# Down-projections with four input pairs as seven products, and up-projection input sums kept in DRAM between loops

**Profile.** The page is one execution under the profiler, slowest core; times in us unless marked ns, Lnnn a source line. Parts: engine busy times, 40 slices in busy tenths (PEclk is TensorE's granted clock), DMA queues, the critical chain, the costliest instruction groups (busy, mean ns, idle before and its releaser), DMA issues.

```text
span 2528.4 us, 32741 instructions
## 1 busy us (share of the span) xinstructions
PE 2509.3 (99%) x11904; PEld 2111.7 (84%) x11904; DVE 1796.1 (71%) x2081; ACT 1316.6 (52%) x1769; POOL 409.8 (16%) x287
## 2 busy tenths in 40 slices
PE   9999999999999999999999999999999999999998
PEld 7889888888888888888889988888888888888887
DVE  5556554555788988899656766565669788978874
ACT  5445454444555544555545554455556545654653
POOL 1001100112212211212002301031132211221110
PEclk9999999999999999999999999999999999999999
DMA  7645556575656556655656655465565565556564
GB/s 244 202 146 152 170 169 191 191 237 180 199 192 203 194 193 208 196 201 195 231 176 186 182 149 158 146 218 174 160 194 194 194 203 183 198 194 214 177 220 155
DMA packets 251124, 478.31 MB, mean 189 GB/s; under 512 B 15152, under 2 KB 38368, under 8 KB 249840
## 3 DMA queue, kind: packets, MB, share of 16 engines
q1 hardware_dynamic: 248416, 464.20, 57.5%
q0 software_dynamic: 2256, 12.13, 1.4%
q10 hardware_dynamic: 320, 0.20, 0.0%
HBM read 474.36 MB, written 2.12 MB: 188 GB/s over the span
## 4 chain that ended last, share of the span: by engine, by line
PE 94%; DVE 2%; issue 1%; ACT 1%; POOL 0%; DMA 0%; ACTq 0%; POOLq 0%; DVEq 0%
PE acc L1536 75%; PE acc L1562 6%; PE unit L1562 4%; PE unit L1590 3%; PE psO L1562 2%; PE psS L1562 2%; PE psO L1761 1%; ACT w_hi L1268 1%; PE psS L1656 0%; DVE w_lo L1883 0%; DVE x_sb L2080 0%; PE unit L1656 0%; ACT p L1410 0%; DVE stat L2117 0%; PE psS L1727 0%
## 5 line engine op out<-in xcount | busy, mean ns | idle before, releaser
L1883 DVE TENSOR_TENSOR w_lo<-w_raw,w_hi 128x1024 fp32r<-128x1024 f32 (+6 forms) x592 | 716.6, 1221 | 480.0 <-ACT w_hi L1268 474.8
L1268 ACT ACTIVATE w_hi<-w_raw 128x1024 fp32r<-128x1024 f32 (+6 forms) x592 | 596.1, 1017 | 462.0 <-PE acc L1536 439.4
L1536 PE MATMUL acc<-w_hi,xT_hi 128*128 128x512 f32 (+4 forms) x2020 | 783.4, 388 | 3.7 <-DVE xT_lo L1991 1.8
L1536 PE MATMUL acc<-w_lo,xT_hi 128*128 128x512 f32 (+4 forms) x2020 | 772.0, 382 | 0.0
L1536 PE MATMUL acc<-w_hi,xT_lo 128*128 128x512 f32 (+4 forms) x2020 | 771.5, 382 | 0.0
L1536 PEld LDWEIGHTS acc<-w_hi,xT_hi 128*128 128x128 f32 x2020 | 379.4, 188 | 73.7 <-issue 5.5
L1536 PEld LDWEIGHTS acc<-w_lo,xT_hi 128*128 128x128 f32 x2020 | 379.1, 188 | 70.0
L1536 PEld LDWEIGHTS acc<-w_hi,xT_lo 128*128 128x128 f32 x2020 | 379.6, 188 | 66.1 <-issue 0.5
L1914 DVE TENSOR_TENSOR w_lo<-w_raw,w_hi 128x1024 fp32r<-128x1024 f32 (+1 forms) x204 | 281.3, 1414 | 51.2 <-ACT w_hi L1292 49.2
L1536 PE MATMUL acc<-w_hi,hT_hi 128*128 128x512 f32 x720 | 281.2, 391 | 0.0
L1536 PE MATMUL acc<-w_lo,hT_hi 128*128 128x512 f32 x720 | 280.2, 389 | 0.0
(11 more groups left out here) (441 smaller groups left out, 3128.7 us busy)
## 6 DMA issues: line engine op xcount, KB each, us to landing
w_raw<-in_w_in SPq DMA_DIRECT2D x168, 512.0 KB, 3.6
w_raw<-in_w_down SPq DMA_DIRECT2D x104, 512.0 KB, 4.3
w_raw<-in_w_up SPq DMA_DIRECT2D x100, 512.0 KB, 4.1
w_raw<-in_w_ffn_down SPq DMA_DIRECT2D x76, 512.0 KB, 4.5
w_raw<-in_w_ffn_gate SPq DMA_DIRECT2D x68, 512.0 KB, 4.3
w_raw<-in_w_ffn_up SPq DMA_DIRECT2D x68, 512.0 KB, 3.9
w_raw<-in_w_out SPq DMA_DIRECT2D x64, 512.0 KB, 4.0
s_raw<-in_w_up SPq DMA_DIRECT2D x28, 512.0 KB, 6.0
```

Of the source, the lines that this page charges most:

```text
L1268: act.activation(w_hi[:, slot, 0:kc, 0:n], w_raw[:, slot, 0:kc, 0:n], ACT.Copy).then_inc(hi_split, 1)
L1536: ins = pe.matmul(ac[t][:, 0:n], a[:, l0 + c, t * P:(t + 1) * P], w[:, slot, c, 0:n], start=start and c == 0 and m == 0, stop=stop and c = ...
L1883: dve.tensor_tensor(w_lo[:, slot, 0:kc, 0:n], w_raw[:, slot, 0:kc, 0:n], w_hi[:, slot, 0:kc, 0:n].bitcast(F32), ALU.subtract).then_inc(lo_ ...
```

**Old kernel.**

| | before |
|---|---|
| time, median of three | 2530.38 us (2529.88 to 2530.49) |
| span of the profiled execution | 2528.4 us |
| TensorE (PE) busy | 2509.3 us, 99% |
| VectorE (DVE) busy | 1796.1 us, 71% |
| ScalarE (ACT) busy | 1316.6 us, 52% |
| GpSimd (POOL) busy | 409.8 us, 16% |
| granted TensorE clock, every slice | 9 tenths or more |
| all of TensorE's waits together, from the view of waits | 11.2 us, the longest 1.5 us |
| from 864 to 1086 us (down-projection of the first block and around it) | PE 221.50, DVE 189.84, ACT 114.14, POOL 42.66 us busy of 222 |
| DMA, mean | 189 GB/s |

**Task.**

```python
D_MODEL, SEQ = 2048, 256
D_FF = 5632          # first block
D_FF_2 = 4 * D_MODEL # second block, 8192

# first block
ff = (jax.nn.silu(z @ w_ffn_gate[l]) * (z @ w_ffn_up[l])) @ w_ffn_down[l]
h = h + ff.astype(h.dtype)
# second block
x = x + jnp.square(jax.nn.relu(hm @ w_up[l])) @ w_down[l]
```

**Patch.** Each half of each of the three `down` steps takes four pairs of chunks as seven products, not three; the last of the four has its weights in the ring of tiles, the others in `s_raw`. The buffers in SBUF are laid out anew: the sums of the hidden inputs and the new `shared` buffers now lie over the space of `a_sum_hi` and `a_sum_lo`, so these are written to DRAM (`keep_sums`) when they have been made and read back after each `down`, 2 x 128 x 1536 float32 values, 1.5 MB. The shared products are first summed in two buffers of 512 columns and then added to `x_sb`, with one add for each quarter; ScalarE copies the first out of PSUM.

```diff
-DOWN_PLANS = ("00101101S0101S1010S01", "00101S0101S1010S11001")
+def sevens(n, plans, home=NEAR, ring=((), ())):
+    return dict(n=n, plans=plans, home=home, ring=ring)
+DOWN = sevens((4, 4), ("001011S010S101S01S01", "0010S101S010S10S1101"), ring=((3,), (3,)))
...
+        two, left_over = block_pair(w, k0, 24, 1024, (), turn, DOWN["plans"][1], g[1], [[x] for x in rest])
+        return with_sums(one, g[0], units) + two + left_over + [("sums_back",)] * more
...
-    S += down("w_ffn_down", 0, 0, "glu6")
+    S += down("w_ffn_down", 0, 0, 4, True, "glu6")
...
-    S += [("relu2_up", 0, 6)] + down("w_down_2", 0, 0, "relu5", "relu6")
-    S += [("relu2_up", 4, 8, "apart")] + down("w_down_2", 24, 8, "relu3", "relu4")
+    S += [("relu2_up", 0, 6)] + down("w_down_2", 0, 0, 0, True, "relu5", "relu6")
+    S += [("relu2_up", 4, 8, "apart")] + down("w_down_2", 24, 8, 0, True, "relu3", "relu4")
...
+        a_sum_hi = arena("a_sum_hi", [P, 4, SEVENS, P], 60, F32R)
+        a_sum_lo = arena("a_sum_lo", [P, 4, SEVENS, P], 66, F32R)
...
+        h_sum_hi = arena("h_sum_hi", [P, 4, N, P], 48, F32R)
+        h_sum_lo = arena("h_sum_lo", [P, 4, N, P], 48 + 2 * N, F32R)
+        shared = arena("shared", [P, 2, COLS], 68)
...
+        keep_sums = nc.dram_tensor("keep_sums", [2, P, 4 * SEVENS * P], F32, kind="Internal")
...
# GpSimd
+                elif s[0] == "x_split":
+                    pool.wait_ge(a_lo_split, at["sums"] + 1)
+                    for i, v in enumerate((a_sum_hi, a_sum_lo)):
+                        pool.dma_start(keep_sums[i], v[:].bitcast(F32).rearrange("p j i q -> p (j i q)")).then_inc(sums_kept, 16)
...
+                elif s[0] == "sums_back":
+                    pool.wait_ge(seven_done, at["seven"] + 1)
+                    pool.wait_ge(shared_added, at["group_added"])
+                    for i, v in enumerate((a_sum_hi, a_sum_lo)):
+                        pool.dma_start(v[:].bitcast(F32).rearrange("p j i q -> p (j i q)"), keep_sums[i]).then_inc(sums_back, 16)
...
# ScalarE
+                elif s[0] == "shared" and s[2] == 0:
+                    to = HOME[s[3]["home"]]["shared"]
+                    act.wait_ge(seven_done, at["seven"] + 1)
+                    if at["added"]:
+                        act.wait_ge(shared_added, at["added"])
+                    act.activation(to[:, 0], psS[:].rearrange("p i k -> p (i k)"), ACT.Copy).then_inc(p1_copied, 1)
...
# TensorE, ahead of the loops
                     pe.wait_ge(a_lo_split, at["sums"])
+                    if at["back"]:
+                        pe.wait_ge(sums_back, 32 * at["back"])
...
# VectorE
                 elif s[0] == "shared":
...
                     if part == 0:
-                        dve.wait_ge(seven_done, at["seven"] + 1)
+                        dve.wait_ge(p1_copied, at["group"])
+                        dve.tensor_tensor(x_(0, 0), x_(0, 0), to[:, 0], ALU.add)
+                        after(dve.tensor_tensor(to[:, 1], to[:, 0], p7, ALU.add))
+                    elif part == 1:
+                        dve.tensor_tensor(to[:, 0], to[:, 1], p6, ALU.add)
+                        after(dve.tensor_tensor(to[:, 1], to[:, 1], p5, ALU.add))
                     else:
                         for t in range(NT):
                             block_read(dve, at["block"] - 1, t)
-                    for b, t, src in (((0, 0, p1), (0, 1, p1), (1, 0, p1), (1, 1, p1)), ((0, 1, p7), (1, 0, p7), (1, 1, p7)),
-                                      ((0, 1, p6), (1, 0, p5), (1, 1, p6)), ((1, 1, p5),))[part]:
-                        ins = dve.tensor_tensor(x_(b, t), x_(b, t), src, ALU.add)
...
+                        if part == 2:
+                            dve.tensor_tensor(x_(0, 1), x_(0, 1), to[:, 0], ALU.add)
+                            dve.tensor_tensor(to[:, 0], to[:, 0], p5, ALU.add).then_inc(shared_read, 1)
+                            after(dve.tensor_tensor(x_(1, 0), x_(1, 0), to[:, 1], ALU.add))
+                            dve.wait_ge(shared_read, at["group"] + 1)
+                        else:
+                            dve.tensor_tensor(x_(1, 1), x_(1, 1), to[:, 0], ALU.add).then_inc(shared_added, 1)
+                            dve.wait_ge(shared_added, at["added"] + 1)
```

More of the change, by code:

```diff
@@ L247, in block_steps, with block_pair @@
     return [("tile", b, k) for k in range(tiles_in(b))] + [("evac", b, (0, 1))]
[L250 to L256, removed]
+def block_pair(w, k0, kc, c0, needs, turn, plan, group, between=()):
+    b = [make_block(w, k0, kc, c0 + 512 * j, 512, "hT", 0, "add", c0 + 512 * j, needs, turn) for j in range(2)]
+    plain = [k for k in range(kc // CK) if not 1 <= k <= group["n"]]
+    k, q, out, part, between = [0, 0], 0, [], 0, [()] + list(between)
     for x in plan:
         if x == "S":
-            out.insert(-1, ("half", 0, q))
-            out.insert(-1, ("half", 1, q))
-            out.append(("seven", b[0], b[1], q))
+            i = max(n for n, y in enumerate(out) if y[0] == "tile")
+            out[i:i] = [("half", h, q, group) for h in range(2)]
+            out.append(("seven", b[0], b[1], q, group))
             q += 1
@@ L266, in block_pair @@
         k[j] += 1
-        out += turns.pop(0) if turns else ()
-        if q == SEVENS and part < 4:
-            out.append(("shared", c0, part))
+        out += between.pop(0) if between else ()
+        if q == group["n"] and part < 4:
+            out.append(("shared", c0, part, group))
             part += 1
@@ L272, in block_pair @@
             out.append(("evac", b[j], (0, 1)))
[L273 to L280, removed]
+    assert k == [len(plain)] * 2 and q == group["n"], (plan, k, q)
+    return out, [("shared", c0, p, group) for p in range(part, 4)]
 def both(name):
@@ L376, in schedule, with group_of, with_sums, down @@
     S += sums_[:3] + both("merged3") + sums_[3:]
-    def down(w, k0, turn, *last):
+    def group_of(plan, half, turn, kc):
+        first = (CK + turn) % kc
+        assert first + CK * max(plan["n"]) <= kc
+        return dict(n=plan["n"][half], summed=max(plan["n"]), l0=first, home=plan["home"], ring=plan["ring"][half], clear=None)
+    def with_sums(steps, group, units):
+        i = [n for n, s in enumerate(steps) if s[0] == "half"][0]
+        return [("h_sums", group, units)] + steps[:i] + [("h_split", group)] + steps[i:]
+    def down(w, k0, turn, units, more, *last):
         needs = (None,) * (6 - len(last)) + last
[L382 to L385, removed]
+        g = [group_of(DOWN, half, turn, 24) for half in range(2)]
+        one, rest = block_pair(w, k0, 24, 0, needs, turn, DOWN["plans"][0], g[0], [both(x) for x in last])
+        two, left_over = block_pair(w, k0, 24, 1024, (), turn, DOWN["plans"][1], g[1], [[x] for x in rest])
+        return with_sums(one, g[0], units) + two + left_over + [("sums_back",)] * more
     gate = lambda j, needs=(): ("w_ffn_gate", 0, DC, 512 * j, 512, "xT", 0, "silu", 0, needs)
@@ L480, in number @@
 def number(steps):
-    out, shapes, wrote, seen, apart, sevenths = [], {}, {}, {}, set(), {}
-    c = dict(tile=0, lead=0, block=0, unit=0, split=0, hidden=0, seven=0, places=0, pairs=0, relus=0, silus=0, sums=0, squares=0, root=0, gained=0)
+    out, shapes, wrote, seen, apart, sevenths, held = [], {}, {}, {}, set(), {}, {}
+    c = dict(tile=0, lead=0, block=0, unit=0, split=0, hidden=0, seven=0, places=0, group=0, added=0, kept=0, back=0, after=2, relus=0, silus=0, sums=0, squares=0, root=0, gained=0)
     ahead = 0
@@ L506, in number @@
             shapes[at["tile"]] = (min(CK, b["kc"] - CK * k), b["n"])
+            at["summed"] = held.get(at["tile"] - RING)
         elif kind == "lead":
@@ L510, in number @@
             c["sums"] += 1
+            c["kept"] += kind == "x_split"
         elif kind == "seven":
+            q, group = s[3], s[4]
+            own = q not in group["ring"]
+            assert own or c["tile"] % RING < RING - 1
             for h in range(2):
-                sevenths[c["tile"]] = (h, c["places"])
-                apart.add(c["tile"])
+                sevenths[c["tile"]] = (h, c["places"] if own else None, group["home"])
+                if own:
+                    apart.add(c["tile"])
+                else:
+                    at["summed", h] = held.get(c["tile"] - RING)
+                    held[c["tile"]] = 2 * (c["seven"] + 1)
                 c["tile"] += 1
@@ L517, in number @@
             c["seven"] += 1
-            c["places"] += 1
+            c["places"] += own
+            if q == group["n"] - 1:
+                c["group"] += 1
+                c["after"] = 0
+        elif kind == "half":
+            at["seven_tile"] = c["tile"] + 1
+        elif kind == "h_sums":
+            s[1]["clear"] = None if s[1]["home"] == NEAR else c["tile"]
+        elif kind == "shared":
+            at["added"] = c["added"]
+            c["added"] += s[2] == 3
+            if s[2] == 3:
+                for j in range(2):
```

(119 more changed lines are left out.)

68 lines of the change are left out of this document (42 added, 26 removed).

**Outcome.** The edit cost 1.8% of the run time.

The changed kernel takes 2575.55 us (2573.64 to 2577.41) against 2530.28 us: a ratio of 1.0179, 95% interval 1.0165 to 1.0194, 45 us slower. The span of the profiled execution is 2573.4 us, 45.0 us more than before.

A forecast was written before the change was run, and what follows sets the result against it. TensorE, busy 99% of the span, was taken to bound the kernel everywhere near the change. Three stops of about 9 us add 27 us, saved matmuls remove 4: +23 us, forecast 2553 us, range 2543 to 2566.

The forecast's parts named there:

- the right sign: Whole kernel: slower, by 23 us, with a chance of 0.90 (0.08 within 0.2%, 0.02 faster).
- three stops of 9 us: Entry of each loop after a down-projection: TensorE stands still for the reload, about 9 us, three times, 27 us added.
- the matmuls saved: Down-projections: one more pair as seven products per half, 6 x 3 x 0.227 = 4.1 us less TensorE work, all on the path.
- the smaller changes: Fewer adds into x and one more split chain per half on VectorE, 86% busy there: should stay hidden.
- 7 to 10 us of transfer: Reload of 1.5 MB over GpSimd's queue, estimated between 5.8 us for 512 KB and 11.1 us for 2 MB.
- The chain: VectorE's add of block 0, split and last shared sum: done about 0.6 us after the down-projection's last matmul.
- the upper side: Top of the range, 2566 us, left wider because no row shows TensorE after so long a pause.
- The strongest way to the other side: Reload lands early enough to hide behind TensorE's queue; only the 4.1 us saving shows: 2526 us, within 0.2% (chance 0.08).

The follow-up runs named there:

- the late wait: Changed kernel, but TensorE waits for the reloaded input sums only before the first product that reads them, not at the loop's entry: 2542.45 us, 1.0049.

**Why the prediction had the right sign and too small a size.**

The forecast was 23 us more: 27 for three stops of 9 us, less 4.1 for the matmuls saved. It became 45. Three sizes failed: the stops took 36.4 us; the half clock behind them, put at nothing in the sum, took 6.4; and the smaller changes, put at nothing, took 6.7 (4.6 before transposes and 2.1 at the first seven products).

- **The main cause.** TensorE waits at the entry of each loop that follows a down-projection for the input sums to come back from DRAM: three stops of 12.0 to 12.4 us, 36.4 of the 45 us by which the kernel is slower (2575.55 against 2530.28 us). With this wait moved to the first product that reads the sums the kernel took 2542.45 us, 33 us less, and the view of waits put the remaining 7.0 us down to the transfer. With three pairs in place of four, moving the same wait alone was worth 30 us (2557.20 to 2527.07). This mechanism was predicted.

- **The mis-sized term: the stop, 9 us predicted, 12.0 measured.** The prediction reckoned 0.6 us from the last matmul to the last shared sum and 7 to 10 us of transfer. Measured were 2.1 us (1001.61 to 1003.68), 0.6 us until GpSimd issued the first transfer, 0.6 us more until the second, and 8.8 us until TensorE went on. The chain was reckoned too short because it left out what VectorE still had to do ahead of it: three earlier operations on the shared sums stood behind a weight split that began only at 997.59, so the add of block 0 began at 1000.66 and not when the last tile but one was done. From the first issue until TensorE went on are 9.4 us, inside the range for the transfer but above its middle; the time until the issue was left out. So of the 3 us missing, 1.5 are the chain, 0.6 the way to the issue and 0.9 the transfer. By the Trainium skill, DMA: Bandwidth & Descriptors, section Anatomy of one DMA, a transfer over GpSimd's queue takes 2.0 us and its bytes at 436 GB/s, an estimate of 3.8 us for each of the two if alone; here their medians are 6.3 and 8.7 us, side by side and beside weight tiles, and no run shows one alone.

- **The term that was missing: the clock.** The prediction noted that no row showed TensorE after such a pause and widened the upper side by some microseconds in all. In the stop the granted clock fell from 1.00 to 0.50, and the first matmuls of 512 columns started 0.427 us apart, not 0.227: 2.0 to 2.2 us a stop, 6.4 in all. The size is read from these starts. With 42 matmuls of no use to the result put into each stop, and nothing else changed, the kernel took 2569.27 us, 6.3 us less by the medians and 4.3 by the spans, with some 1.7 us of half clock still left behind two of the pauses of 2 us that remained: that run shows the direction. That such starts give the right size is borne out with three pairs: the wait at the entry cost 30.1 us over the late wait, 21.8 of it stops and 8.1, by the starts, half clock. The Trainium skill, TensorE: Matmul & The Clock Gate, section Part 1, gives 1.2 GHz for an idle engine and 426.7 ns from start to start at 512 columns; the trace agrees with both.

- **"The smaller changes should stay hidden" was wrong for the order of steps.** The new order of steps puts the first seven products of a down-projection two plain tiles earlier. GpSimd's weight sum for them then runs beside one of VectorE's splits, which takes 3.40 us in place of 1.2; the transposes behind it came late, and TensorE waited 4.6 us in two places. With that weight sum held back until after the transposes (on the kernel with the late wait) the split took 1.21 us, the wait fell to 0.4 us, and the time went from 2542.45 to 2536.10 us; part of these 6.3 us is half clock, which follows the two waits in the kernel with the late wait but not in the changed kernel. The Trainium skill, SBUF — State Buffer, section SBUF: two separate sides, says that the pair of ports that VectorE and GpSimd share is "an exclusive lock, not a bandwidth split"; the trace agrees in that the split beside the 3.15 us sum ended 1.1 us after it (1984.62 against 1983.54), about the 1.2 us that a split takes alone. The other small changes, the shared sums in buffers of their own and the copy of the first on ScalarE, did stay hidden: with them, three pairs and the late wait the kernel took 2527.07 us.

- **The saving of 4.1 us was not all there.** The matmuls are gone (18 fewer), but in each down-projection the first seven products wait 0.7 us for their weight sums, which have two plain tiles less of lead: 2.1 us of the 4.1 are given back on the spot.

- **What the fourth pair costs.** With three pairs and the reload still waited for at the entry the kernel took 2557.20 us, 18.4 us less than with four. The stops account for 14.0 of it (21.8 in place of 35.8 us): with three pairs the last shared sum is added 1.9 us before the down-projection's end (the first one) and not 2.1 us behind it, and so the transfer leaves earlier. The waits before the transposes are 4.6, those of the first seven products 2.1, and the matmuls give 4.1 back: 16.6 us. Half clock goes the other way: behind the shorter stops it takes 8.1 us, 1.7 more than with four pairs. That leaves 14.9 us; the other 3.5 were not traced one by one.

- **The strongest way to the other side**, that the transfer would hide behind queued work, did not happen in the change, since the wait stands ahead of all work of the loop. It is what happens with three pairs and the wait at the first use: 2527.07 us, a ratio of 0.9991 (0.9981 to 1.0000) to the kernel before, with no wait for the reload in the view. So keeping the sums in DRAM need cost nothing; where it is waited for, and when it can start, is what costs.

**What to carry to other kernels.**

When a buffer is given up and fetched back, find the last reader or writer of the space and the first user of the data, and lay the wait on the first user: 9.5 us of work stood between the loop's entry and the first product that needed the sums. Price a stop of TensorE at its length and the half clock behind it. Saving matmuls by moving work earlier in a list of steps moves the helpers' work too: look at what VectorE and GpSimd now do at the same time.

**What was not expected of the hardware.**

- Pauses of about 2 us were followed by half clock in some places (1.92 and 2.10 us with the stops filled, 2.06 us with the late wait) and not in others (2.14 us with the stops filled, 2.31 and 2.65 us with the late wait); what tells these apart is not settled here. Nor does a shorter stop cost less clock: behind stops of 7.9, 7.1 and 6.9 us (three pairs, wait at the entry) 3.0, 2.7 and 2.5 us were lost, behind those of 12 us 2.2, 2.0 and 2.2.
- An add of VectorE of 0.68 us took 2.89 us beside a GpSimd sum of 2.89 us, and with the transfer left out this alone kept the stop at 4.2 us where 2.1 were expected.
